# Mixer B's last probabilities move inside the third gate group

## The edit

In the schedule, the stage `pB1` moves ahead of `oB0`. Its transposes are issued by TensorE ahead of the fourth tile of G2. On VectorE, B1's normalisation and the normalisation of the sample's rows come first in G2; of the low parts of tiles that G2 made, one stays, and the next two are made behind the sample's probabilities, in one batch with three of the four that stood there; the fourth comes behind the sample's row products. On ScalarE, the exponentials of the sample's rows come ahead of the high part in G2.

```diff
-         ... "G1", "pB0", "sB1", "srow", "G2", "oB0",
-         "pB1", "sprob", "oB1", "sval", "ssum", "G3", ...
+         ... "G1", "pB0", "sB1", "srow", "G2", "pB1",
+         "oB0", "sprob", "oB1", "sval", "ssum", "G3", ...
@@ split_at
     if n >= TILE0["G3"]:
         return LATE[engine].get(n, ())
+    if engine == "DVE" and n > TILE0["G2"]:
+        return ()
     return range(upto(n - 1) + 1, upto(n) + 1)
...
-SOFTMAX = {"QB": 0, "QZ": 1, "zA": 2, "G0": 3, "G1": 4, "G2": 5}
+SOFTMAX = {"QB": 0, "QZ": 1, "zA": 2, "G0": 3, "G1": 4}
@@ TensorE, project
                 for i in range(TILES_OF[s]):
+                    if s == "G2" and i == 3:
+                        probs_t(5)
@@ TensorE, the schedule
                 elif s[:2] in ("pA", "pB"):
-                    probs_t(UNITS.index(s[1:]))
+                    if s != "pB1":
+                        probs_t(UNITS.index(s[1:]))
@@ ScalarE, the schedule
+                    if s == "G2" and i == 0:
+                        rows_exp()
                     for n in split_at(TILE0[s] + i, "ACT"):
                         hi_part(n)
                     if s == "QA" and i == 2:
                         forget_parts()
-                    if s == "G2" and i == 0:
-                        rows_exp()
@@ VectorE, the schedule
+                    if s == "G2" and i == 0:
+                        normalize(5)
+                        rows_normalized()
                     for n in split_at(TILE0[s] + i, "DVE"):
                         lo_part(n)
                     if s == "QA" and i == 2:
                         forget_log()
-                    if s == "G2" and i == 0:
-                        rows_normalized()
@@ VectorE, sprob and sval
                     dve.wait_ge(S["logo"], 16)
-                    for n in LONG_WAIT:
+                    for n in range(TILE0["G3"] + 2, LONG_WAIT[-1]):
                         lo_part(n)
                 elif s == "sval":
...
                         used(V.tensor_tensor(row[:, 0:w], b[0:n, 0:w], const[0:n, C_SEL:C_SEL + w], ALU.mult), turn)
+                    lo_part(LONG_WAIT[-1])
```

## What the kernel has to compute

```python
h = rmsnorm(x, g_pre)
qa, ka, va, fa, za, qb, kb, vb, zb, ga, gb = split(h @ w_in)
o_a, o_b = attend(...)          # softmax(q k^T + bias) v, prompt blocks and the sample's row
u_a = (o_a * silu(za)) @ w_br_a
u_b = (o_b * silu(zb)) @ w_br_b
merged = sigmoid(ga) * u_a + sigmoid(gb) * u_b
x = x + rmsnorm(merged @ w_out, g_post)
x = x + sigmoid(x @ w_ple_gate) * rmsnorm(p @ w_ple, g_ple)
```

## The kernel as it stood

| | before |
|---|---|
| median of 3 runs | 245.59 us (245.09 to 247.3) |
| profiled execution, its time | 248.07 us |
| its span, slowest core (core 4) | 246.2 us, granted TensorE clock 0.943 |
| spans of the 8 cores | 242.0 to 246.2 us |
| TensorE busy | 234.1 us (95%) |
| VectorE busy | 164.7 us (67%) |
| ScalarE busy | 130.2 us (53%) |
| chain that ended last | TensorE 69%, VectorE 21%, ScalarE 3%, DMA 3% |

### Its profile

The page is one execution under the profiler, slowest core; times in us unless marked ns, Lnnn a source line. Parts: engine busy times, 40 slices in busy tenths (PEclk is TensorE's granted clock), DMA queues, the critical chain, the costliest instruction groups (busy, mean ns, idle before and its releaser), DMA issues.

```text
span 246.2 us, 3773 instructions; the slowest of 8 cores (242.0 to 246.2 us)
## 1 busy us (share of the span) xinstructions
PE 234.1 (95%) x1426; PEld 177.9 (72%) x1426; DVE 164.7 (67%) x297; ACT 130.2 (53%) x196; POOL 37.7 (15%) x52
## 2 busy tenths in 40 slices
PE   7799999988999999989999999999799999999993
PEld 6489948944977888779778997995567265655673
DVE  1685897995734813453158557846997559997895
ACT  3868188405534612561445217637287549696361
POOL 2032169300000006665300000000000003000000
PEclk9888999999999989989998899999997998888999
DMA  6995759999942773999998996984855999994001
GB/s 106 308 317 171 236 185 254 254 173 232 303 124 88 216 210 119 284 200 256 178 112 236 294 303 227 238 290 168 266 162 176 272 319 249 261 332 53 3 0 44
DMA packets 17302, 50.60 MB, mean 205 GB/s; under 512 B 4689, under 2 KB 4949, under 8 KB 17140
## 3 DMA queue, kind: packets, MB, share of 16 engines
q1 hardware_dynamic: 14836, 43.12, 61.6%
q0 software_dynamic: 2160, 7.21, 12.9%
q10 hardware_dynamic: 288, 0.04, 0.1%
HBM read 49.38 MB, written 3.32 MB: 214 GB/s over the span
## 4 chain that ended last, share of the span: by engine, by line
PE 69%; DVE 21%; ACT 3%; DMA 3%; issue 3%; SPq 0%; DVEq 0%; ACTq 0%
PE pj L626 53%; DVE w_lo L1174 9%; DMA xT<-in_xT 3%; PE tr L860 3%; PE tr L973 2%; PE sc L821 1%; ACT w_hi L992 1%; PE sc L820 1%; PE tr L841 1%; PE tr L809 1%; PE tr L797 1%; DVE probT L1322 1%; PE pj L647 1%; PE tr L639 1%; PE sc L831 1%
## 5 line engine op out<-in xcount | busy, mean ns | idle before, releaser
L1174 DVE TENSOR_TENSOR w_lo<-w_raw,w_hi 128x1024 fp32r<-128x1024 f32 x75 | 89.3, 1219 | 25.4 <-ACT w_hi L992 25.1
L992 ACT ACTIVATE w_hi<-w_raw 128x1024 fp32r<-128x1024 f32 x75 | 76.8, 1051 | 25.1 <-PE pj L626 21.3
L626 PE MATMUL pj<-h_hi,w_hi 128*128 128x258 f32 (+2 forms) x224 | 65.7, 293 | 0.0
L626 PE MATMUL pj<-h_hi,w_lo 128*128 128x258 f32 (+2 forms) x224 | 64.4, 288 | 0.0
L626 PE MATMUL pj<-h_lo,w_hi 128*128 128x258 f32 (+2 forms) x224 | 64.3, 287 | 0.0
L626 PEld LDWEIGHTS pj<-h_hi,w_hi 128*128 128x128 f32 x224 | 44.2, 197 | 3.2 <-issue 1.5
L626 PEld LDWEIGHTS pj<-h_lo,w_hi 128*128 128x128 f32 x224 | 44.3, 198 | 0.0
L626 PEld LDWEIGHTS pj<-h_hi,w_lo 128*128 128x128 f32 x224 | 44.2, 198 | 0.0
L626 PE MATMUL pj<-w_hi,h_hi 128*66 128x512 f32 x72 | 29.0, 402 | 1.0 <-DVE w_lo L1174 1.0
L626 PE MATMUL pj<-w_hi,h_lo 128*66 128x512 f32 x72 | 28.5, 396 | 0.0
L626 PE MATMUL pj<-w_lo,h_hi 128*66 128x512 f32 x72 | 28.3, 393 | 0.0
(11 more groups left out here) (301 smaller groups left out, 339.1 us busy)
## 6 DMA issues: line engine op xcount, KB each, us to landing
w_raw<-in_w SPq DMA_DIRECT2D x75, 512.0 KB, 7.0
xT<-in_xT SPq DMA_DIRECT2D x8, 257.0 KB, 7.5
out_buf<-in_buf POOLq DMA_DIRECT2D x6, 256.0 KB, 11.2
out_buf<-in_buf POOLq DMA_DIRECT2D x3, 254.0 KB, 10.1
toep<-gen_dram POOLq DMA_DIRECT2D x4, 176.0 KB, 9.8
w_raw<-in_w SPq DMA_DIRECT2D x2, 256.0 KB, 6.3
kv_buf<-in_buf POOLq DMA_DIRECT2D x2, 256.0 KB, 4.9
x_own<-in_xo POOLq DMA_DIRECT2D x1, 264.0 KB, 5.9
```

The lines of the kernel that those rows point to most:

```text
L626: ins = mm(out, lhs[a], rhs[b], start=first and i == 0, stop=last and i == 2)
L992: af(hi_of(n)[:, :], raw(n)[:, :], ACT.Copy).then_inc(S["hi"], 1)
L1174: V.tensor_tensor(lo_of(n)[:, :], raw(n)[:, :], hi_of(n)[:, :].bitcast(F32), ALU.subtract).then_inc(S["lo_v"], 1)
```

## Measured

The edit saved 0.56% of the run time.

The change makes the kernel a little faster: 244.91 us median of 20 runs (243.06 to 248.2) against 246.51 us for the kernel before in the same comparison; the ratio is 0.9944, with a 95% interval of 0.9922 to 0.9966. That is 0.56%, some 1.4 us (0.0056 x 246.51), where 2.3 us were forecast. Later comparisons on two chips gave 0.9977 (0.9948 to 1.0007) and 0.9959 (0.9928 to 0.9991). Ratios, and averages over timed runs, leave out runs in a second, slower state of the chip, in which one die or single cores run longer at a lower clock.

The account below looks back on a forecast made before the run. TensorE was taken to set the pace around the change; 0.4 (wait) + 1.3 (B1's outputs at slow clock) + 0.6 (value products) = 2.3 us, so 245.6 - 2.3 = 243.3 us, range 241.7 to 245.3.

Parts of the forecast that it names:

- The wait: TensorE's 0.44 us stand before the sample's probabilities, for late copies of B1's transposes, would go: 0.4 us.
- The clock: TensorE's clock would stay up through B1's outputs and the sample's value products: 1.3 + 0.6 us gained.
- the stop: TensorE's 0.44 us idle between B1's transposes (184.22 us) and the sample's probabilities (185.80 us), shortly before the clock falls.
- What brings the clock down: The 0.44 us stop and the sample's tiny products preceded the fall; without the stop the clock was expected to stay up.
- The price of one fall: Slow clock costs 1.3 us in B1's outputs (2.63 against B0's 1.34) and about 0.6 us in the value products.
- The gain of 0.4 to 0.9 us: Fallback case: if TensorE's clock falls all the same, only this is gained, giving about 245 us.
- From a core to the kernel: All 2.3 us were taken as on the path, since TensorE has no other idle time until the tail.
- The other side: Two low parts join VectorE's 4.61 us batch; tail tiles 3 us late, clock no better, would give about 248 us.
- the queue has the slack: Weight buffers refilled some 5 us later were thought not to delay the tail's tiles.

Follow-up runs that it names:

- Later comparisons on two chips: The unedited changed kernel timed again against the kernel before: ratio 0.9977 (0.9948 to 1.0007) on one chip, 0.9959 (0.9928 to 0.9991) on another.
- three traces of the changed kernel: Changed kernel, unedited, traced at first and in two repeats: 4, 6 and 5 of eight cores fall; stage 16.40 us without a fall; ratios 0.9944, 0.9977, 0.9959.
- two traces of the kernel before: Kernel before, unedited, traced at first and beside the changed kernel's last repeat: 6, then 8 of eight cores fall, two at double cost (20.0 us) each time.
- the first pair of traces: One trace each of the kernel before and the changed kernel, from the first measurement; slowest cores 246.2 and 243.3 us.

## Review

### Why the prediction had the right sign and too large a size

The main cause of what was measured: by moving mixer B's last transposes ahead of the third gate group's last tile, the change takes 0.39 us of waiting from TensorE on every core. It does not end the fall of TensorE's clock, which was to bring most of the forecast gain; in the traces it ends only the cases in which the clock stays low for twice as long. From the group's first product to the next group's first, a core takes 16.79 us before and 16.40 us after when the granted clock stays at 1.00, and 18.4 and 18.0 us when it falls to 0.50, the lower of the two levels.

- **The wait, forecast 0.4 us: right.** It is 0.39 us on the cores whose clock stays up, as a balance: the stop ahead of the sample's probabilities is gone, and a shorter one of 0.2 us now stands ahead of B0's outputs. With B1's transposes put back behind the group and all else kept, TensorE waited 0.72 us for the copies, the stretch took 16.94 us, and the kernel was no faster than before (ratio 1.0014, 0.9979 to 1.0049). So it is the tile of work behind the transposes that hides most of the copies.
- **The clock, forecast 1.9 us: this step failed.** The prediction said that the clock would stay up once the stop was gone, "since what preceded its fall was this stop and the tiny products of the sample", and blamed both together. The stop is gone and the products are still there: in three traces of the changed kernel 15 of 24 cores still fall, against 14 of 16 in two traces of the kernel before, and a fall costs the same 1.6 us. What did change in the traces is its length: 4 of the 16 cores paid 3.2 us before, none of the 24 after. In the timed runs little of this shows: averaged over all cores, the granted clock went from 0.9890 to 0.9895 on one chip and from 0.9882 to 0.9888 on another, a rise within its uncertainty (0.0011 and 0.0007) and worth some 0.1 us (an estimate, 0.0005 x 240 us), where 1.9 us were forecast.
- **What brings the clock down, the stop and the small products together: right only in part.** Three throwaway products among the sample's small ones left two falls of eight in the changed kernel (mean granted clock of the timed runs 0.995 on the chip where it is 0.9895 without them), and seven of eight in the kernel before (0.988), where the stop stands ahead of them. So the small products have a part in the fall without that stop, and the stop with the transposes ahead of it brings the clock down even where the small products are filled. Which of the two, the stop or the place of the transposes, does so there, and why the fall is twice as long only where the stop stands right ahead of the small products, stays open.
- **The price of one fall, forecast 1.3 + 0.6 us: a little high.** The prediction compared B1's outputs with B0's, 1.34 us. At full clock B1's own take 1.54 us and the value products 3.60 us, so the fall on that core cost 1.1 us in the outputs (2.63 - 1.54) and 0.5 us in the value products (4.11 - 3.60), 1.6 us in all. The gain of 0.4 to 0.9 us that the prediction gave for a clock that falls all the same is close to what two later comparisons show, 0.6 and 1.0 us (0.0023 x 243.8 and 0.0041 x 244.0 us).
- **From a core to the kernel: not weighed.** The prediction read the fall on one core, the slowest, and took the whole of it as the kernel's gain. The time is that of the slowest of eight cores, and while more than half of them fall, one that fell ends last: in each of the three traces of the changed kernel the slowest core had fallen. A gain that reaches some cores only, as a fall avoided does, can hardly reach the maximum; this is argued from the traces and was not tested by itself. Averaged over cores and timed runs, the span of a core goes down by 0.60 and 0.72 us on two chips, of which 0.39 us are the wait and the rest, 0.2 to 0.3 us, is about twice the uncertainty of 0.14 us.
- **The other side, weight tiles that come late: it did not happen.** The batch of low parts on VectorE grew from four to five (4.61 to 5.74 us), and the buffers come free later. From there to the end TensorE, on the slowest core of the first pair of traces, waited 0.2 us for a low part in either kernel, and from the fourth gate group on all cores of both kernels take 48.6 to 48.8 us on one chip. That the queue has the slack was right.
- **The size of 1.4 us in the first comparison** (ratio 0.9944, 0.9922 to 0.9966) is more than the two later ones show (0.9977 and 0.9959), though the intervals overlap. In the first pair of traces the kernel before also had more time at a granted 0.81 than the kernel after, much of it at places that the change does not touch: of the 2.9 us between the slowest cores, 1.90 us arose ahead of the third gate group, where both kernels run the same stream, and only 0.30 us from its first product to the next group's. On the two chips of the later comparisons no trace shows 0.81. Whether this added to the first figure or it is chance stays open.

The Trainium skill, "TensorE: Matmul & The Clock Gate", Part 1, says that the array's clock is gated by how busy the engine has been and that the same kernel can change level at different places from run to run. The traces agree with the second: one instruction stream, and 4, 6 and 5 of eight cores fall in three traces. With the first they agree only if "busy" is not the profile's busy time, since a TensorE shown as 2.00 us busy of 2.00 us falls to 0.50 behind the sample's small products. No run here separates the transposes in that stretch from the small products.

### What to carry to other kernels

Put a transpose whose copy the next step needs one tile of other work ahead of that step: here it took 0.39 us away on every core, and the row had shown it (0.44 us). Before a fall of the clock is booked as a gain, look at all cores for those that run the same stream without falling; they show what it is worth (here 1.6 us). Ask also whether the stretch ahead can bring it about even when the visible stop is gone. Where the slowest of eight counts, weigh a gain by how it changes the worst core and not the average one.

### What the runs showed of the hardware that was not expected

- The clock falls behind a stretch in which the profile shows TensorE fully busy: on core 0 of the changed kernel it is at 1.00 with 2.00 us busy in each of two windows (182 to 186 us, the sample's small products within), then at 0.73 and 0.50. Busy time in the profile does not tell whether the clock will hold.
- A throwaway product of 128x256 between small products costs 0.63 us at full clock, where the same product ahead of the tail's transposes takes 0.43 and 0.49 us in the kernel before (228.16 to 228.59 and 228.83 to 229.32 us); filling of this kind costs more here (1.9 us for three) than a fall (1.6 us).
- A granted clock of 0.81, between the two levels, appears on every core in the first trace of either kernel, at least twice and for some 4 to 22 us at a time (from 206 to 228 us on the slowest core of the kernel before, with TensorE busy throughout), and in none of the six traces on the two chips of the later runs.
